# Decode cache tiles turned on VectorE, decode scores in one burst a sequence on 32x32 array tiles

## The chip, the cores and the metric

The kernel runs on one core of a Trainium2 chip. The metric is device time in microseconds of one execution, the median of several runs. All data are fp32.

## What is computed

The reference is one inference step of a two-layer decoder. Layer 0 is an RWKV-7 time mixing, layer 1 a multi-head latent attention. There is a prompt of 512 tokens and a decode batch of 8 sequences with one new token each. The change touches only the attention of layer 1, and in it the decode part: each of the 8 sequences has 8 heads that look at 2048 cached keys (16 pages of 128), which are stored as latents of 256 numbers and rotary keys of 64.

```python
def _attend_block(q_lat, q_pe, c_kv, k_pe, q_pos, k_pos):
    s = (jnp.einsum('bqhc,bkc->bhqk', q_lat, c_kv).astype(jnp.float32)
         + jnp.einsum('bqhr,bkr->bhqk', q_pe, k_pe).astype(jnp.float32)) * ATTN_SCALE
    s = jnp.where(k_pos[None, None, None, :] <= q_pos[None, None, :, None], s, -jnp.inf)
    p = jax.nn.softmax(s, axis=-1)
    return jnp.einsum('bhqk,bkc->bqhc', p.astype(c_kv.dtype), c_kv)
...
past_ckv = cache_kv_latent[page_table].reshape(DB, past_len, KV_LORA)
past_kpe = cache_k_rope[page_table].reshape(DB, past_len, QK_ROPE)
```

The product of queries with keys contracts over the latent, so the keys must lie with the latent on the partitions. The gather brings them with the key on the partitions, so they are turned on the way.

## The kernel before

The program is written by hand, engine by engine: one block each for SyncE (DMA queue), ScalarE (ACT), TensorE (PE), GpSimd (POOL) and VectorE (DVE). Every engine runs its instructions in the order in which they stand, and semaphores order the engines against each other. Nothing is scheduled by a planner.

The attention of layer 1 is one loop of 32 steps, `n`, with `s = n // 4` and `g = n % 4`. A step does two things that have nothing to do with each other but share the engines. For the **prompt** it treats head `s` and row tile `g` (128 query rows against `g + 1` key tiles of 128): `scores` (PE, L1629 and L1630, into the one bank `bk[:, 0]`), `row_max` (DVE, L2300 to L2302), `row_exp` (ACT, L908), `row_scale` (DVE, reciprocal L2307 and scaling L2308), `turn_rows` (PE, L1636), `rows_turned` (ACT, L914), `row_values` (PE, L1645), and `gate_head` (DVE, L2312) once a head. The scores of step n + 1 stand ahead of the rest of step n on PE and wait for the exp of step n.

For the **decode** part a step treats a quarter of sequence `s`, 4 of its 16 pages. `turn_cache` (PE, L1658 and L1661) turns 4 x 2 latent tiles and 2 tiles of rotary keys into PSUM (`pj`). `cache_turned` copies them out: ACT the latents to `KC` (L920), DVE the rotary keys to `KR` (L2318). One step later `cache_scores` (PE, L1677 and L1679) forms the products with the queries, four at a time on column tiles 128 rows high and 32 columns wide. Once a sequence, in the next sequence's steps, follow `decode_max` (DVE, L2322 and L2324), `decode_exp` (ACT, L925), `turn_weights` (PE, L1686), `weights_turned` (ACT, L930), `decode_values` (PE, L1695) and `values_stored` (DVE, L2328). An fp32 product is two PE instructions, a transpose one.

POOL gathers a sequence's cache (L1832 and L1835) into one of three buffers; the gather of sequence `s` waits until the values of `s - 3` are done. SyncE moves the rotary queries into a padded buffer ahead of the loop (L549), loads the output weights near its end (L552) and stores the result (L556). Ahead of the loop PE forms keys (L1604), values (L1613) and the latent queries (L1620, stored by ACT at L901). Behind it come the output projection (L1428) and, between its tiles, the rest of the decode part.

The order on PE in the loop, of which the change alters the lines that name the cache:

```python
for n in range(NSTEP):
    if n + 1 < NSTEP: scores(n + 1)
    if n >= 1: cache_scores(n - 1); row_values(n - 1)
    if s >= 1 and g == 2: turn_weights(s - 1)
    turn_rows(n); turn_cache(n)
    if s >= 1 and g == 3: decode_values(s - 1)
```

(written here on fewer lines than in the kernel.)

Of the kernel before, what the change touches and what calls it, by code (L numbers as in the profile page):

```python
# [26 lines left out]
ALU = mybir.AluOpType  # L27
ACT = mybir.ActivationFunctionType
AX_X = mybir.AxisListType.X

# [50 lines left out]
def build(nc, d, o):  # L81

    ctx = ExitStack()
    with ctx:
# [93 lines left out]

        def two(ap):

            return ap.rearrange("p (a n) -> p a n", a=2)
# [76 lines left out]
        KC = [x.rearrange("p (a k) -> p a k", a=2) for x in (ring[:, 2, 3072:4096], qag[:, 0:1024])]  # L258
        decg = decbuf[:, :, :, :].rearrange("p a b c -> p (a b c)")
        KR = [decg[:, 0:256], decg[:, 256:512]]  # L260
# [125 lines left out]
        s_sa1 = sem("attention_exp_done")  # L386
        s_sd2 = sem("attention_rows_scaled")
# [4 lines left out]
        s_kt = sem("cache_tiles_turned")  # L392
        s_kta = sem("cache_tiles_turned_by_act")
        s_ktd = sem("cache_tiles_turned_by_dve")
# [16 lines left out]
        s_qpd = sem("decode_q_rope_moved")  # L411
        s_do = sem("decode_output_done")
# [58 lines left out]
        def _(sp):  # L471
# [92 lines left out]
        def _(act):  # L564
# [351 lines left out]
            def cache_turned(n):  # L916
                act.wait_ge(s_kt, n + 1)
                if n >= 2:
                    act.wait_ge(s_ds, n - 1)
                mark(A(KC[n % 2], pj[:, 0, :, :], ACT.Identity), s_kta)  # L920

            def decode_exp(s):
                act.wait_ge(s_dsd, s + 1)
                act.wait_ge(s_dpt, s)
                mark(A(drow, pj[:, 1, 1, :], ACT.Exp, scale=SCALE, bias=nmx[:, 1:2], accum_out=den4[:, s:s + 1]), s_dsa)  # L925
# [6 lines left out]
            row_exp(0)  # L932
            for n in range(NSTEP):
# [25 lines left out]
        def _(pe):  # L959
# [688 lines left out]
            def turn_cache(n):  # L1648
                s, g = n // TT, n % TT
                v = s % 3  # L1650
                if g == 0:
                    pe.wait_ge(s_ck[v], 32 * (s // 3 + 1))
                pe.wait_ge(s_kta, n)
                pe.wait_ge(s_ktd, n)
                for k in range(4):
                    ks = slice(k * P, (k + 1) * P)
                    for a in range(2):
                        tr(pj[:, 0, a, ks], CK[v][:, 4 * g + k, a * P:(a + 1) * P], ident[:, :])  # L1658
                for k in range(2):
                    c0 = (4 * g + 2 * k) * ROPE  # L1660
                    last = tr(pj[:, 1, 0, k * P:(k + 1) * P], CRg[v][:, c0:c0 + P], ident[:, :])  # L1661
                last.then_inc(s_kt, 1)

            def cache_scores(n):

                s, g = n // TT, n % TT
                pe.wait_ge(s_kta, n + 1)
                pe.wait_ge(s_ktd, n + 1)
                if g == 0:
                    pe.wait_ge(s_dsa, s)  # L1670
                gs = slice(g * P, (g + 1) * P)
                for a in range(3):
                    for k in range(4):
                        ks = slice(k * P, (k + 1) * P)
                        out = pj[k * G32:k * G32 + H, 1, 1, gs]
                        if a < 2:
# [813 lines left out]
```

## Time and profile before

| what | us |
|---|---|
| median of 3 runs | 1071.62 |
| lowest and highest | 1068.67, 1071.75 |
| span of the profiled execution, first to last instruction | 1064.6 |
| attention loop, first scores to first tile of the output projection | 824 to 980 |

The profiled execution has its span only; 7.0 us of the median lie outside it. A page of the profile gives the busy time of the engines; PEld is PE's weight load, which overlaps its matmuls. A timeline row gives the start, the time from the first start to the last end of a run of like instructions, the engine, the line and the shapes. In brackets stands the idle time of the engine ahead of the row and the engine that ended it. Several matmuls are under way at once on PE, so the time of a row holds the latency of its last one.

### The profile page before, as it was taken

What the parts mean: (1) busy time and instruction counts of PE and PEld (TensorE: products, weight loads), DVE (VectorE), ACT (ScalarE), POOL (GpSimd) and SP (SyncE); (2) the same over time, 40 slices, a digit from 0 to 9 for tenths busy, and PEclk for the clock granted to TensorE, in tenths of its full rate; (3) what the DMA queues carried; (4) which work ended last, traced back from release to release, by engine and by line L of the source; (5) the groups of instructions that cost most, each with busy time, mean ns of one, the idle gap of its engine ahead of it and who ended that gap; (6) DMA issues with size and microseconds to landing.
All of it is one profiled execution on the core that took longest, in us unless ns stands there. A gap on an engine that the chain in (4) does not pass through costs nothing.

```text
span 1064.6 us, 24231 instructions
## 1 busy us (share of the span) xinstructions
PE 996.8 (94%) x10667; PEld 721.0 (68%) x10667; DVE 494.4 (46%) x968; ACT 342.6 (32%) x692; POOL 88.2 (8%) x146
## 2 busy tenths in 40 slices
PE   3789999999999999999999799999899999999996
PEld 1467767777776777767655477887675777776576
DVE  3974354553635454363555534575103554543105
ACT  2232333224233322323320334423223444453102
POOL 0011010011101011010100110000010001000101
PEclk9899999999999999999999899999999999999988
DMA  8602040220404022040162644017332223424002
GB/s 352 263 2 80 2 163 2 83 82 2 163 2 149 16 83 82 2 163 2 52 276 81 264 175 158 2 39 289 113 121 60 79 100 125 174 100 160 1 0 81
DMA packets 20137, 110.35 MB, mean 104 GB/s; under 512 B 7224, under 2 KB 11968, under 8 KB 13888
## 3 DMA queue, kind: packets, MB, share of 16 engines
q1 hardware_dynamic: 14144, 85.18, 21.4%
q0 software_dynamic: 2304, 20.97, 5.4%
q10 hardware_dynamic: 3584, 2.65, 0.8%
q8 instruction: 84, 1.38, 0.5%
q14 instruction: 21, 0.17, 0.0%
HBM read 102.27 MB, written 5.19 MB: 101 GB/s over the span
## 4 chain that ended last, share of the span: by engine, by line
PE 85%; DVE 7%; ACT 3%; DMA 2%; issue 2%; SPq 0%; ACTq 0%; DVEq 0%
PE pj L1038 21%; PE pj L1507 7%; PE pj L1428 6%; PE pj L1593 3%; PE pj L1279 3%; PE pj L1658 3%; PE bk L1149 2%; PE bk L967 2%; PE bk L1645 2%; PE bk L1155 2%; PE bk L1573 2%; PE pj L1448 2%; PE bk L1162 2%; DVE XM L1908 2%; PE pj L1677 2%
## 5 line engine op out<-in xcount | busy, mean ns | idle before, releaser
L1038 PE MATMUL pj<-XM,ring 128*128 128x260 f32 x992 | 251.7, 394 | 3.3 <-DVE R L1956 2.0
L1038 PEld LDWEIGHTS pj<-XM,ring 128*128 128x128 f32 x992 | 177.5, 190 | 40.2 <-issue 11.8
L1507 PE MATMUL pj<-R,ring 128*128 128x256 f32 (+1 forms) x352 | 78.3, 384 | 0.0
L1507 PEld LDWEIGHTS pj<-R,ring 128*128 128x128 f32 x352 | 66.6, 190 | 10.9 <-issue 0.9
L2016 DVE TENSOR_TENSOR arena<-arena,bk 128x512 f32<-128x512 f32 x40 | 27.5, 688 | 76.0 <-PE bk L1162 76.0
L676 ACT ACTIVATE ring<-bk 128x512 f32<-128x512 f32 x40 | 23.9, 597 | 106.7 <-PE bk L1155 106.4
L2011 DVE TENSOR_TENSOR arena<-bk,arena 128x512 f32<-128x512 f32 x40 | 27.7, 692 | 43.0 <-PE bk L1149 43.0
L1989 DVE TENSOR_TENSOR ring<-bk,arena 128x512 f32<-128x512 f32 x32 | 22.1, 689 | 35.0 <-PE bk L1104 34.4
L1279 PE MATMUL pj<-R,ring 128*128 128x512 f32 x64 | 32.4, 618 | 1.2 <-DMA ring<-in_w_out 1.2
L908 ACT ACTIVATE arena<-bk,arena 128x128 f32<-128x128 f32 (+3 forms) x32 | 16.9, 528 | 51.6 <-DVE arena L2302 51.6
L1162 PEld LDWEIGHTS bk<-arena,ring 64*64 64x64 f32 x1280 | 22.3, 134 | 15.6 <-issue 15.6
L1149 PEld LDWEIGHTS bk<-arena,ring 64*64 64x64 f32 x1280 | 22.3, 134 | 15.6 <-DVE arena L2016 10.1
L1908 DVE SCALAR_TENSOR_TENSOR XM<-R,vecs 128x520 f32<-128x520 f32 x48 | 32.6, 755 | 0.1
L1428 PE MATMUL pj<-XM,R 128*128 128x384 f32 (+1 forms) x128 | 32.3, 413 | 0.0
L1593 PE MATMUL pj<-arena,ring 128*128 128x260 f32 x144 | 31.8, 383 | 0.0
L1238 PEld LDWEIGHTS bk<-arena 64*64 64x64 f32 x224 | 10.9, 131 | 29.4 <-DVE arena L2044 19.1
L1593 PEld LDWEIGHTS pj<-arena,ring 128*128 128x128 f32 x144 | 27.3, 190 | 4.2
L1428 PE MATMUL pj<-XM,ring 128*128 128x384 f32 (+1 forms) x128 | 29.1, 384 | 0.8 <-DVE XM L2312 0.8
L1788 POOL TENSOR_SCALAR R<-R,vecs,arena 128x520 f32<-128x520 f32 x8 | 7.1, 888 | 262.0 <-ACT R L642 262.0
L1448 PE MATMUL pj<-R,ring 128*128 128x256 f32 x128 | 28.6, 380 | 0.0
L1149 PE MATMUL bk<-arena,ring 64*64 64x64 f32 x1280 | 27.8, 224 | 0.0
L1162 PE MATMUL bk<-arena,ring 64*64 64x64 f32 x1280 | 27.8, 224 | 0.0
(366 smaller groups left out, 1770.6 us busy)
## 6 DMA issues: line engine op xcount, KB each, us to landing
ring<-in_ada SPq DMA_DIRECT2D x10, 2048.0 KB, 8.9
ring<-in_w_in SPq DMA_DIRECT2D x8, 2048.0 KB, 7.3
XM<-in_ada SPq DMA_DIRECT2D x6, 2048.0 KB, 13.4
ring<-in_b_w_in SPq DMA_DIRECT2D x3, 2048.0 KB, 7.7
ring<-in_w_out SPq DMA_DIRECT2D x2, 2048.0 KB, 8.1
R<-in_xT SPq DMA_DIRECT2D x2, 1040.0 KB, 6.0
R<-in_xT SPq DMA_DIRECT2D x1, 2080.0 KB, 12.3
XM<-in_Sd SPq DMA_DIRECT2D x1, 2048.0 KB, 18.5
```

Source lines behind the costliest of these rows:

```text
L1038: last = mm(out, w[:, e, k, :], XM[:, e, k, a * HALF:(a + 1) * HALF], start=(k == 0), stop=(k == KT - 1))
L1149: last = mm(bk[x, cp, c], Mab[r, 2 * q + j, :], Tt[r, 2 * q + j, :], start=True, stop=True)
L1162: last = mm(bk[r, 2 + j, c], Tm[x, 2 * q + cp, :], Zt[x, 2 * q + cp, :], start=True, stop=True)
L1279: last = mm(pj[:, t // 2, t % 2, :], w[:, k, t * P:(t + 1) * P], R1[:, k, 0:T], start=(k == 0), stop=(k == KT - 1))
L1428: last = mm(pj[:, u // 2 % 2, u % 2, 0:c.stop - c.start], w[:, k, :], OG[:, k, c], start=(k == 0), stop=(k == KT - 1))
L1448: last = mm(pj[:, w // 2 % 2, w % 2, 0:T // 2], wt[:, k, :], R1[:, k, c], start=(k == 0), stop=(k == KT - 1))
L1507: last = mm(pj[:, v // 2 % 2, v % 2, 0:c.stop - c.start], w[:, k, e * P:(e + 1) * P], H1[:, k, c], start=(k == 0), stop=(k == KT - 1))
L1593: last = mm(pjs[(B_Q + u) % 2][:, a, :], w[:, k, u % 8 * P:(u % 8 + 1) * P], qa[:, k, a * HALF:(a + 1) * HALF], start=(k == 0), stop=(k == ...
L1658: tr(pj[:, 0, a, ks], CK[v][:, 4 * g + k, a * P:(a + 1) * P], ident[:, :])
L1908: mark(V.scalar_tensor_tensor(XM[:, dst, k, :], R2[:, k, :], vecs[:, V_MU + mu, k:k + 1], R1[:, k, :], ALU.mult, ALU.add), s_xm)
L2011: then(V.tensor_tensor(Zt.rearrange("p (q c) t -> p c q t", c=2), by_head(0), mask, ALU.mult), s_Ze)
L2016: mark(V.tensor_tensor(t4, t4, by_head(2), ALU.subtract), s_Te)
```

## The change

PE no longer turns the cache. DVE turns each quarter of a sequence with two instructions, which transpose every 32x32 block of the 128 partitions in its place (`turn_cache`, now in DVE's block). A block's partitions then hold 32 latent columns, and its free axis 32 keys, so each quarter of the partitions holds other keys. `KC` and `KR` have four buffers, one for each quarter of the sequence, of which two lie where the value weights `UV` were; `UV` is loaded again after the last scores.

The scores of a sequence are formed once, in step `g == 3`, by `decode_products`: 8 blocks of the latent and 2 of the rotary part, times 4 quarters of the sequence, times 4 quarters of the partitions. Each is a product on one 32x32 tile of the array, 8 queries wide and 128 keys long, and the four row quarters write four banks of `pj`. For that the queries must lie on all four quarters of the partitions: SyncE spreads them with 16 DMAs for the rotary part beside 2 for the padded buffer, and 16 for the latent part, ahead of the first burst. `decode_max` reduces over four banks, and `decode_exp` reads them in another order.

The row scale goes from DVE to ACT; DVE keeps the reciprocal. `turn_weights` and `decode_values` move one step ahead. PE waits for the last decode exp ahead of the output projection, and for the second load of `UV`.

```diff
+        decode_scores = pj[:, :, :, 0:P].rearrange("p a b x -> p (a b) x")
...
-        KC = [x.rearrange("p (a k) -> p a k", a=2) for x in (ring[:, 2, 3072:4096], qag[:, 0:1024])]
+        R2u = R2g[:, 4 * N:4 * N + 2048]
+        KC = [x.rearrange("p (b t k) -> p b t k", b=2 * TT, t=4)
+              for x in (R2u[:, 0:1024], R2u[:, 1024:2048], ring[:, 2, 3072:4096], qag[:, 0:1024])]
+        KR = [ckvT[:, i // 2, (i % 2) * 256:(i % 2) * 256 + 256].rearrange("p (b t k) -> p b t k", b=2, t=4) for i in range(4)]
...
             for hp in range(2):
-                for e in range(2):
-                    sp.dma_start(qz[e * ROPE:(e + 1) * ROPE, e, hp:H:2, :], QP[hp * ROPE:(hp + 1) * ROPE, :, T:N]).then_inc(s_qpd, 16)
+                sp.dma_start(qz[0:ROPE, 0, hp:H:2, :], QP[hp * ROPE:(hp + 1) * ROPE, :, T:N]).then_inc(s_qpd, 16)
+                for rb in range(2):
+                    r0 = hp * ROPE + rb * G32
+                    for q in range(4):
+                        sp.dma_start(qr4[q * G32:(q + 1) * G32, rb, hp:H:2, :], QP[r0:r0 + G32, :, T:N]).then_inc(s_qpd, 16)
+            sp.wait_ge(s_ba, B_L + 1)
+            for b in range(4):
+                for q in range(4):
+                    sp.dma_start(q4[q * G32:(q + 1) * G32, b:2 * TT:4, :, :], qlat[b * G32:(b + 1) * G32, :, :, :]).then_inc(s_q4, 16)
             for i in range(2):
                 sp.wait_ge(s_dv, NS - 2 + i)
                 sp.dma_start(WO[i], d["b_w_out"][i]).then_inc(s_bw[i], 16)
+            sp.wait_ge(s_ds, NS)
+            sp.dma_start(UV, d["uv"]).then_inc(s_uv, 16)
...
+            def row_scale(n):
+                w = (n % TT + 1) * P
+                act.wait_ge(s_rc, n + 1)
+                mark(A(PNs[n % 2][:, 0:w], PNs[n % 2][:, 0:w], ACT.Copy, scale=mx[:, 1:2]), s_sd2)
...
                 rows_turned(n)
-                cache_turned(n)
+                if n + 1 < NSTEP:
+                    row_scale(n + 1)
...
+            def decode_products(s):
+
+                pe.wait_ge(s_ktd, 4 * s + 4)
+                pe.wait_ge(s_dsa, s)
+                for b in range(2 * TT + 2):
+                    for j in range(4):
+                        for q in range(4):
+                            r, out = slice(q * G32, (q + 1) * G32), pj[j * G32:j * G32 + H, q // 2, q % 2, 0:P]
+                            if b < 2 * TT:
+                                last = mm(out, q4[r, b, :, s], KC[j][r, b, :, :], start=(b == 0), stop=False)
+                            else:
+                                last = mm(out, qr4[r, b - 2 * TT, :, s], KR[j][r, b - 2 * TT, :, :], start=False, stop=(b == 2 * TT + 1))
                 last.then_inc(s_ds, 1)
...
                 if n + 1 < NSTEP:
                     scores(n + 1)
-                if n == 1:
-                    pe.wait_ge(s_qpd, 64)
-                if n >= 1:
-                    cache_scores(n - 1)
+                if g == 3:
+                    if s == 0:
+                        pe.wait_ge(s_qpd, 288)
+                        pe.wait_ge(s_q4, 256)
+                    decode_products(s)
                 if n >= 1:
                     row_values(n - 1)
-                if s >= 1 and g == 2:
+                if s >= 1 and g == 1:
                     turn_weights(s - 1)
                 turn_rows(n)
-                turn_cache(n)
-                if s >= 1 and g == 3:
+                if s >= 1 and g == 2:
                     decode_values(s - 1)
-            cache_scores(NSTEP - 1)
             row_values(NSTEP - 1)
             pe.wait_ge(s_pog, H)
+            pe.wait_ge(s_dsa, NS)
...
+            def turn_cache(n):
+                s, g = n // TT, n % TT
+                if g == 0:
+                    dve.wait_ge(s_ck[s % 3], 32 * (s // 3 + 1))
+                    dve.wait_ge(s_ds, s)
+                ts = slice(4 * g, 4 * g + 4)
+                mark(V.transpose(KC[g], CK[s % 3][:, ts, :].rearrange("p t (b k) -> p b t k", k=G32)))
+                mark(V.transpose(KR[g], CR[s % 3][:, ts, :].rearrange("p t (b k) -> p b t k", k=G32)), s_ktd)
...
                 if n + 1 < NSTEP:
-                    row_scale(n + 1)
-                cache_turned(n)
+                    turn_cache(n + 1)
+                    row_reciprocal(n + 1)
                 if s >= 1 and g == 3:
                     values_stored(s - 1)
+            decode_max(NS - 1)
             gate_head(H - 1)
-            decode_max(NS - 1)
```

## Rows read from the trace of the kernel before

**Rows 1.** The page: span, busy share of the engines, the chain that ended last.

```profile
...
span 1064.6 us, 24231 instructions
...
PE 996.8 (94%) x10667; PEld 721.0 (68%) x10667; DVE 494.4 (46%) x968; ACT 342.6 (32%) x692; POOL 88.2 (8%) x146
...
PE 85%; DVE 7%; ACT 3%; DMA 2%; issue 2%; SPq 0%; ACTq 0%; DVEq 0%
...
```

**Rows 2.** Table of stretches: us, busy us (instructions) by engine, PEclk, DMA share, GB/s.

```profile
...
824.00:843.00 19.00, 16.79 (x153) 13.08 (x154) 8.42 (x28) 7.70 (x18) 0.94 (x1) 0.84 0.30 111
...
881.00:900.00 19.00, 18.33 (x222) 13.71 (x218) 9.61 (x28) 9.12 (x20) 1.87 (x2) 1.00 0.37 141
...
```

**Rows 3.** Timeline of PE, 893 to 914: start, us, engine, line, operation, out<-in, count.

```profile
...
894.57 0.39 PE L1629 MATMUL bk<-XM 128*128 128x128 f32 x2
...
895.84 0.63 PE L1677 MATMUL pj<-ring,arena 128*8 128x128 f32 x16 [0.67 <-ACT ring L920]
...
899.01 1.91 PE L1695 MATMUL bk<-ring,arena 128*8 128x256 f32 x32
...
902.70 0.97 PEld L1645 LDWEIGHTS bk<-arena,XM 128*128 128x128 f32 x8 [0.22 <-issue]
...
903.80 1.04 PE L1658 MATMUL pj<-ident,ring 128*128 128x128 f32 x8
...
904.67 0.38 PE L1661 MATMUL pj<-ident,ring 128*128 128x128 f32 x2
...
906.73 0.40 PE L1679 MATMUL pj<-decbuf,arena 128*8 128x128 f32 x8
...
908.69 1.02 PE L1629 MATMUL bk<-XM 128*128 128x512 f32 x2
...
913.69 0.39 PE L1629 MATMUL bk<-XM 128*128 128x128 f32 x2
...
```

**Rows 4.** Timeline of PE, 300 to 301.5: a burst on 64x64 tiles; its page group.

```profile
...
300.66 0.69 PE L1149 MATMUL bk<-arena,ring 64*64 64x64 f32 x32
...
L1149 PE MATMUL bk<-arena,ring 64*64 64x64 f32 x1280 | 27.8, 224 | 0.0
...
```

**Rows 5.** Groups by line: shapes, count, busy us, mean ns, idle before and its releasers.

```profile
...
L2318 DVE COPY decbuf<-pj 128x256 f32<-128x256 f32 x32 | 13.6, 425 | 23.2 <-PE pj L1661 22.3
...
L2301 DVE TENSOR_REDUCE arena<-bk 128x1 f32<-128x512 f32 x8 | 5.5, 692 | 0.3
...
L2308 DVE TENSOR_SCALAR arena<-arena 128x512 f32<-128x512 f32 x8 | 3.9, 488 | 0.3
...
L2308 DVE TENSOR_SCALAR arena<-arena 128x128 f32<-128x128 f32 x8 | 2.3, 288 | 0.3
...
L1952 DVE TENSOR_TENSOR_SCAN R<-arena,R 128x520 f32<-128x520 f32 x8 | 9.9, 1242 | 4.1 <-ACT R L642 3.9
...
```

**Rows 6.** Timeline of DVE and ACT in the same stretch.

```profile
...
903.96 0.69 DVE L2312 TENSOR_TENSOR XM<-bk,XM 128x512 f32<-128x512 f32 x1
...
910.61 0.30 DVE L2300 TENSOR_TENSOR bk<-bk,arena 128x128 f32<-128x128 f32 x1 [1.24 <-PE bk L1630]
...
911.67 0.15 DVE L2302 TENSOR_SCALAR arena<-arena 128x1 f32<-128x1 f32 x1
...
911.86 0.69 ACT L908 ACTIVATE arena<-bk,arena 128x512 f32<-128x512 f32 x1 [1.95 <-DVE arena L2302]
...
912.74 0.16 DVE L2307 RECIPROCAL arena<-arena 128x1 f32<-128x1 f32 x1 [0.91 <-ACT arena L908]
...
```

**Rows 7.** Timeline, 800 to 842: SyncE's queue and the fifth scores.

```profile
...
814.82 2.69 SPq L549 DMA_DIRECT2D arena<-R  x4
...
838.91 0.39 PE L1629 MATMUL bk<-XM 128*128 128x128 f32 x2
...
```

**Rows 8.** DMA issues from 780 us: queue, count, KB each, median us to landing.

```profile
...
R<-in_b_w_out SPq DMA_DIRECT2D x1, 2048.0 KB, 8.7
...
arena<-R SPq DMA_DIRECT2D x4, 8.0 KB, 1.9
...
```

More of the change, by code:

```diff
@@ L29 @@
 AX_X = mybir.AxisListType.X
+AX_XY = mybir.AxisListType.XY
 P = 128
@@ L411, in build @@
         s_qpd = sem("decode_q_rope_moved")
+        s_q4 = sem("decode_queries_spread")
         s_do = sem("decode_output_done")
@@ L924, in decode_exp @@
                 act.wait_ge(s_dpt, s)
-                mark(A(drow, pj[:, 1, 1, :], ACT.Exp, scale=SCALE, bias=nmx[:, 1:2], accum_out=den4[:, s:s + 1]), s_dsa)
+                mark(A(drow.rearrange("p (t b k) -> p b t k", t=4, b=4), decode_scores.rearrange("p b (t k) -> p b t k", t=4),
+                       ACT.Exp, scale=SCALE, bias=nmx[:, 1:2], accum_out=den4[:, s:s + 1]), s_dsa)
             def weights_turned(s):
@@ L932, in _ @@
             row_exp(0)
+            row_scale(0)
             for n in range(NSTEP):
@@ L1646, in row_values @@
                 last.then_inc(s_po, 1)
[L1648 to L1676, printed above, removed]
-                            mm(out, qlat[:, a, :, s], KC[n % 2][:, a, ks], start=(a == 0), stop=False)
-                        else:
-                            last = mm(out, qz[:, k % 2, :, s], KR[n % 2][:, (k // 2) * P:(k // 2 + 1) * P], start=False, stop=True)
+            def decode_products(s):
[9 more added lines that the diff above has]
+                                last = mm(out, qr4[r, b - 2 * TT, :, s], KR[j][r, b - 2 * TT, :, :], start=False, stop=(b == 2 * TT + 1))
                 last.then_inc(s_ds, 1)
@@ L1694, in decode_values @@
                         q = slice(j * G32, j * G32 + H)
-                        last = mm(bk[q, 3, 0:KVL], prT[:, i, q], CK[v][:, 4 * i + j, :], start=(i == 0), stop=(i == 3))
+                        last = mm(bk[q, 3, 0:KVL], prT[:, i, q], CK[v][:, 4 * j + i, :], start=(i == 0), stop=(i == 3))
                 last.then_inc(s_dv, 1)
@@ L1759, in _ @@
             pe.wait_ge(s_dvd, 2)
+            pe.wait_ge(s_uv, 32)
             for h in range(H):
@@ L2302, in row_max, with row_reciprocal @@
                 then(V.tensor_scalar(nmx[:, 0:1], mx[:, 0:1], -SCALE, None, ALU.mult), s_sd1)
-            def row_scale(n):
-                w = (n % TT + 1) * P
+            def row_reciprocal(n):
                 dve.wait_ge(s_sa1, n + 1)
-                then(V.reciprocal(mx[:, 1:2], den[:, 0:1]))
-                then(V.tensor_scalar(PNs[n % 2][:, 0:w], PNs[n % 2][:, 0:w], mx[:, 1:2], None, ALU.mult), s_sd2)
+                then(V.reciprocal(mx[:, 1:2], den[:, 0:1]), s_rc)
             def gate_head(h):
@@ L2312, in gate_head @@
                 then(V.tensor_tensor(OG[:, h, 0:T], bk[:, 2, :], GATE[:, h, 0:T], ALU.mult), s_pog)
[L2314 to L2318 removed]
+            def turn_cache(n):
[6 more added lines that the diff above has]
+                mark(V.transpose(KR[g], CR[s % 3][:, ts, :].rearrange("p t (b k) -> p b t k", k=G32)), s_ktd)
             def decode_max(s):
[L2321 to L2322 removed]
+                dve.wait_ge(s_ds, s + 1)
+                then(V.tensor_reduce(m4[:, s:s + 1], decode_scores, AX_XY, ALU.max))
                 dve.wait_ge(s_dsa, s)
@@ L2357, in _ @@
             row_max(0)
-            row_scale(0)
+            dve.wait_ge(s_bm, B_L + 1)
+            turn_cache(0)
+            row_reciprocal(0)
             for n in range(NSTEP):
```

22 lines of the change are left out of this document (5 added, 17 removed).

## The prediction

> **What bounds the kernel now.** I read the page's head first: the span is 1064.6 us, TensorE (PE) is busy for 94% of it and holds 85% of the chain that ended last [rows 1]. That is a mean over many stages, so the second view is the table of stretches, cut to the attention loop that the change touches. From 881 to 900 us PE is busy 18.33 of 19.00 us at the full clock, VectorE (DVE) 9.61 and ScalarE (ACT) 9.12 [rows 2]. The loop is bound by PE, and only a shorter PE stream, or shorter waits of PE, can shorten it. The third view is the timeline of one sequence, four loop steps: the same scores instruction starts at 894.57 and at 913.69 [rows 3], so a sequence takes 19.12 us, and eight of them are about 153 us of the span. The rest of the kernel is untouched.
>
> Where PE's time goes in a step, from the same rows: eight cache transposes take 1.04 us from first start to last end and two more 0.38; without the last one's latency that is about 0.11 us each, 1.10 a step. The 16 and 8 score products take 0.63 and 0.40, of which about 0.65 is stream. Around them PE waits for ACT's copy of the turned tiles (0.67 before the products) and 0.22 of issue before the row values [rows 3]. So cache work is 4 x 1.75 = 7.0 us of PE's stream in a sequence, plus some 2 us of waits.
>
> **What is removed and added on PE.** Removed: those 7.0 us and the wait for ACT's 128x1024 copy. Added: one burst a sequence, 10 x 4 x 4 = 160 fp32 products. An fp32 product is two instructions here (8 products of a step are the 16 of the row), so 320 of 128 columns. Its price stands nowhere in the trace of before, since no 32x32 tile runs there. From below: a full-array instruction of 128 columns costs 0.11 us; four column tiles of the same length finish 16 in 0.63 us, (0.63 - 0.27) / 15 = 24 ns each, where the latency 0.27 is that of the pair of transposes, 0.38 - 0.11 [rows 3], and four 64x64 tiles of 64 columns finish 32 in 0.69, (0.69 - 0.22) / 31 = 15 ns each [rows 4]. Both are the full array's time shared by four, so tiles overlap completely as far as the trace goes. If sixteen do too, an instruction costs 0.11 / 16 = 6.9 ns and the burst 2.2 us, with the last one's latency 2.45. From above: if only four tiles run at once, 320 x 27 ns = 8.7, with latency 9.0. I take 2.8, close to the low end, because both rows with tiles scale in full; the 0.35 over the floor is for filling sixteen tiles and the change of tile form.
>
> **DVE.** Removed a step: the 128x256 copy (0.425) and the row scale (0.29 to 0.49) [rows 5]. Added: a transpose of 128x1024 and one of 128x256. No DVE transpose is in the trace. From below, the SBUF to SBUF row scale runs at (488 - 288) / 384 = 0.52 ns an element, which gives 0.76 + 0.35 = 1.1 us. From above, the slowest form per element, the scan of 128x520 in 1242 ns, is 2.4 ns an element: 2.45 + 0.61 = 3.06. Reduce and copy run at (692 - 425) / 256 = 1.04 ns an element: 1.22 + 0.42 = **1.64 us**. I take that one; a transpose reads every element once, as they do.
>
> **ACT.** It loses the 1.02 us copy and gains the row scale, at most the 0.69 of an exp of the same shape [rows 6]. It gets shorter at every width but the largest, where it stays under the removed copy, and it was half idle: nothing on the path. The scale now waits for DVE's reciprocal, which stands behind the cache transpose; only the row transposes wait for it, and they are not in the loop of waits below.
>
> **The loop after the change.** With PE lighter (13 us of stream a sequence: scores 4.4, row values 2.6, turns 1.6, decode values 1.7, products 2.8) and DVE at some 13.5, neither is full, and the hand-offs set the period. I follow DVE's order through one sequence, in legs that each start with a row maximum.
> - Second row tile: maximum 0.95 (1.21 at 512 keys from 910.61 to 911.82 [rows 6], 0.13 less for each 128 keys fewer), the decode maximum 0.94 (0.69 and 0.15 and their hand-offs), gate_head 0.73, transposes 1.64, reciprocal 0.2. All on DVE: 4.4.
> - Third: maximum 1.08, exp 0.77 (0.88 at 512 keys to the next engine's start, from 911.86 to 912.74 [rows 6]), scores of 512 keys 1.92 (908.69 to 910.61 [rows 3, 6]), longer than DVE's 1.84 beside them: 3.8.
> - Fourth: maximum 1.21 and transposes 1.64, until the burst may start, since it waits for all four cache tiles: 2.9. PE's decode values of 1.91 [rows 3] lie beside it.
> - First of the next sequence: the burst, then the next cache tile's transposes, which wait for it because the turned tiles have one buffer each, then reciprocal 0.2 and the copy of the values, 0.43 as for the 128x256 copy: burst + 2.3.
>
> Sum: 13.4 + burst. To it I add the 0.22 of issue that PE shows before the row values of every step, 0.9 a sequence. With 2.8 that is **17.1 us against 19.12**, 2.0 saved, 16 in eight sequences. The two cache steps that the old loop runs after the last scores are balanced by the burst at the end of the new one, so head and tail of the loop I leave as they are, but for the DMAs.
>
> **The other edits.** SyncE issues 34 small DMAs for the spread queries where it issued 4. Those 4 took 2.69 us from 814.82, 0.67 each [rows 7]. At that price the 18 for the rotary part end at 826.7, and the 16 for the latent part, which stand behind them and behind ACT's last projection, at 837.4; with 1.9 us to landing [rows 8] they are there at 839. The first burst stands behind the fifth scores, which ran at 838.91 before [rows 7]; it would now come at about the same time, since at the start of the loop PE's clock is not full (0.84 from 824 to 843 [rows 2]). Between 0 and 3 us, once: I take 1.5. The value weights are loaded again, 1 MB behind two loads of 2 MB of which the last needs 8.7 us [rows 8]: half of that after them, over 20 us before their use; cover lost, it would cost that half, 4.4. SyncE's wait for the last burst holds only that load and the outputs. The new wait of PE for the last decode exp lies beside the last row values and gate_head; uncovered it costs under 0.9. The cache gathers are released a step earlier: they stay hidden.
>
> Total: 16 - 1.5 = 14.5. The median 1071.62 is 7.0 over the profiled span; I take 14.5 from the median: **1057**.
>
> **The rivals.**
> - **The burst is not sixteen tiles wide (slower).** Place: the burst, once a sequence; DVE's next transposes and all behind them wait for it. It decides from 19.12 - 0.9 - 13.4 - 0.2 = 4.6 us, 14 ns an instruction. At the 15 ns of the 64x64 row: 5.1 with latency, 19.4 a sequence, 1075. At four tiles at once: 9.0, 23.3 a sequence, 1107. For it: the trace has never had more than four tiles in flight, and a sixteen-wide round needs many more instructions looked at ahead. Against: four-tile rows show no loss at all. Chance 0.22, more of it near 1075. The Trainium skill (TensorE: Matmul & The Clock Gate, Part 1) states a floor of about 25 ns from start to start however short a matmul is; by it the burst would be 8.0 us and the time near 1100. The 64x64 row's 15 ns speaks against it, and I give it no more than a part of this chance.
> - **DVE's transposes cost 3.06 us a step (slower).** Legs one, three and four grow by 1.42 each and the second by 0.57, 4.8 a sequence, 39 in all: 1096. For it: nothing shows the price. Chance 0.08.
> - **They cost 1.1 us (faster).** Legs one, three and four shrink by 0.54: 1.6 a sequence, 1044. Chance 0.10.
> - **The clock.** From 824 to 843 us the granted clock is 0.84 [rows 2], a mixture of PE's two levels, 2.4 and 1.2 GHz, right behind short products with much waiting; the new loop has more waits in it. At 1.2 GHz the 13 us of PE's stream take twice as long. Against: the stretch from 881 keeps 1.00 [rows 2] although PE waits in every step. Chance 0.04, near 1085, some sequences at the lower level.
>
> **How the numbers follow.** My forecast, 1050 to 1066 by its bounds (burst 2.45 to 3.5, DMAs 0 to 3, issue gaps 0.5 to 1.5 a sequence), has 0.56. Two in ten may be left out: from the fast transposes' 1045 below to 1080 above, which takes in the near part of the first rival. A measurement of this kernel tells some 0.3%, 3.2 us, from no change. Faster: the forecast, the fast transposes, little else: 0.65. Same: the first rival about its deciding point: 0.10. Slower: 0.25.
>
> **What would show it.** In the changed profile: the burst's 320 instructions from first start to last end (2.5 to 3.1 right, over 4.6 wrong); the 128x1024 transpose at 1.2 us; a period of about 17.1 us between equal scores; the reciprocal waiting behind the transpose but PE waiting mostly for DVE; the spread queries landing near 839 us; a full clock in the loop. The prediction is wrong if the burst or the transposes cost twice, or if the legs overlap more or less than I let them.

## The result, and the profile after

The changed kernel takes 1122.57 us (median of 4 runs, 1120.88 to 1125.41) against 1070.77 (1068.67 to 1071.75) of the kernel before beside it: the ratio is 1.0493, 95% interval 1.0473 to 1.0513. It is 52 us slower, where 14.5 us faster was predicted, and it lies outside the range.

The profile's page after, and the line of the instruction queue from the page of the kernel before [rows 1 for the rest]:

```profile
span 1121.6 us, 27073 instructions
...
PE 1003.6 (89%) x12139; PEld 714.8 (64%) x12139; DVE 515.1 (46%) x968; ACT 327.1 (29%) x692; POOL 88.4 (8%) x146
...
q8 instruction: 96, 1.57, 0.6%
...
PE 80%; DVE 8%; issue 6%; DMA 3%; ACT 2%; SPq 1%; ACTq 0%; DVEq 0%
```

```profile
q8 instruction: 84, 1.38, 0.5%
```

PE's share falls from 94% to 89%, and "issue", time in which an engine waits for nothing that the profile shows, goes from 2% to 6% of the chain. The q8 line (packets, MB) is how PE's instructions come: 1.57 MB in 96 packets is 16 KB a packet, and 2 x 12139 products and weight loads in 96 packets are 253 instructions each. From here on a page is such a packet of instructions: 128 products with their loads. A product here is one matmul instruction; the 160 fp32 products of the prediction are 320 of them.

One burst in the timeline of PE after (start, us, engine, line, operation, tiles, count; in brackets the idle time before, with its releaser):

```profile
919.00 0.49 PE L1647 MATMUL bk<-XM 128*128 128x128 f32 x2
919.33 0.39 PE L1648 MATMUL bk<-arena,R 128*128 128x128 f32 x2
919.64 0.32 PE L1675 MATMUL pj<-R,decbuf 32*8 32x128 f32 x8
...
919.84 0.29 PE L1675 MATMUL pj<-arena,decbuf 32*8 32x128 f32 x4
919.95 0.50 PE L1675 MATMUL pj<-R,decbuf 32*8 32x128 f32 x10
...
923.16 0.27 PE L1675 MATMUL pj<-ring,decbuf 32*8 32x128 f32 x1 [1.03 <-issue]
...
924.54 0.45 PE L1677 MATMUL pj<-arena 32*8 32x128 f32 x17
929.10 1.26 PE L1677 MATMUL pj<-arena 32*8 32x128 f32 x41 [4.10 <-issue]
930.28 1.01 PE L1663 MATMUL bk<-arena,XM 128*128 128x128 f32 x3
...
946.79 0.49 PE L1647 MATMUL bk<-XM 128*128 128x128 f32 x2
```

The same scores start at 919.00 and at 946.79: a sequence of 27.8 us, against 19.12 before [rows 3]. The burst goes from 919.64 to 930.36. Its 320 products run for 5.0 us of that; in the rest PE stands still twice, waiting for issue. Without the last latency of 0.27 the products up to the first pause, 151 from 919.64 to 922.13, start 14.8 ns apart, and those between the pauses, 923.16 to 925.00, 12.4. The latter are exactly 128, one page. The rate is not even: the first 32, two for each of the sixteen tiles, start from 919.64 to 919.86, 7 ns apart, about the forecast's 6.9; only from the 33rd on, at 919.95, do the products start further apart. In the eight bursts (6.57, 7.19, 11.54, 10.71, 10.27, 10.00, 8.91 and 9.90 us, 75.1 in all) the pauses move forward from one to the next by some 21 products, as borders of pages do when a sequence has a little over three pages; the table of stretches agrees: 222 products in a stretch of one sequence before [rows 2], less 40 transposes and 96 score products, and 320 more, are 406, or 3.2 pages.

The longest waits of PE and DVE after (waiting line, releaser, us in all, times, longest):

```profile
PE pj L1675 <- issue: 19.8, 7, 4.6
...
PE pj L1677 <- issue: 12.8, 3, 4.9
...
DVE R L2317 <- PE pj L1677: 59.7, 7, 10.8
```

The ten pauses are 32.6 us, and 35.3 from one product's start to the next. The trace ties them to the pages: each of the ten ends 1.2 to 1.6 us after a packet of q8 has been moved. DVE's transposes wait 59.7 us for the bursts. The second thing that the pauses do stands in the table of stretches (us, busy us (instructions) by engine, PEclk, DMA share, GB/s):

```profile
824.00:843.00 19.00, 14.90 (x59) 9.70 (x58) 7.66 (x19) 4.54 (x13) 0.94 (x1) 0.64 0.41 126
...
919.60:928.00 8.40, 4.36 (x280) 3.22 (x280) 0.74 (x3) 1.02 (x3) 1.65 (x2) 1.00 0.81 304
928.00:934.80 6.80, 5.70 (x58) 4.72 (x58) 2.31 (x5) 0.89 (x2) 0.00 (x0) 0.50 0.05 17
```

Behind the long pause the granted clock is 0.50, the level of 1.2 GHz, for 6.8 us, in which PE does the row values and the next products at half speed. In all the clock is at 0.50 for 61 us of the loop, the first 17 of them at its start, against 6 before, where the stretch from 881 kept 1.00 [rows 2].

What was priced well stands in the groups (count, busy us, mean ns) and on SyncE's queue:

```profile
L2318 DVE STREAM_TRANSPOSE arena<-ring 128x256 f32<-128x256 f32 x32 | 12.9, 402 | 0.0
L2317 DVE STREAM_TRANSPOSE R<-ring 128x1024 f32<-128x1024 f32 x10 | 12.5, 1245 | 40.0 <-PE pj L1677 39.8
...
L935 ACT ACTIVATE arena<-arena 128x512 f32<-128x512 f32 x8 | 5.8, 722 | 3.9 <-DVE arena L2305 3.9
```

```profile
820.13 5.16 SPq L559 DMA_DIRECT2D arena<-R  x8
...
826.01 6.51 SPq L559 DMA_DIRECT2D arena<-R  x8
832.57 10.78 SPq L563 DMA_DIRECT2D decbuf<-arena  x16
```

### The profile page after: what moved, and what is told of

Its sections match the earlier page's. It is cut to its first block, busy times and chain, and to the rows that moved or that the text cites. A ratio compares the mean times of both kernels' runs of the same rounds, so it can differ in the third digit from the quotient of the medians.

```text
span 1121.6 us, 27073 instructions
## 1 busy us (share of the span) xinstructions
PE 1003.6 (89%) x12139; PEld 714.8 (64%) x12139; DVE 515.1 (46%) x968; ACT 327.1 (29%) x692; POOL 88.4 (8%) x146
## 3 DMA queue, kind: packets, MB, share of 16 engines
q8 instruction: 96, 1.57, 0.6%
## 4 chain that ended last, share of the span: by engine, by line
PE 80%; DVE 8%; issue 6%; DMA 3%; ACT 2%; SPq 1%; ACTq 0%; DVEq 0%
PE pj L1056 20%; PE pj L1525 7%; PE pj L1446 5%; PE pj L1611 3%; PE pj L1675 3%; PE pj L1297 3%; PE pj L1466 2%; PE bk L1167 2%; PE bk L985 2%; PE bk L1173 2%; DMA XM<-in_ada 2%; PE bk L1591 2%; PE bk L1180 2%; PE bk L1647 2%; PE bk L1663 1%
## 5 line engine op out<-in xcount | busy, mean ns | idle before, releaser
L1675 PE MATMUL pj<-R,decbuf 32*8 32x128 f32 x1024 | 31.0, 287 | 14.7 <-issue 14.1
L1647 PE MATMUL bk<-XM 128*128 128x128 f32 (+3 forms) x64 | 29.3, 544 | 15.2 <-ACT arena L924 15.2
L1663 PEld LDWEIGHTS bk<-arena,XM 128*128 128x128 f32 x160 | 28.3, 244 | 17.5 <-issue 12.8
L930 ACT ACTIVATE arena<-bk 128x128 f32<-128x128 f32 (+3 forms) x32 | 13.8, 433 | 85.2 <-PE bk L1654 85.2
L1611 PE MATMUL pj<-arena,ring 128*128 128x260 f32 x144 | 34.8, 408 | 0.0
L1663 PE MATMUL bk<-arena,XM 128*128 128x128 f32 x160 | 31.2, 337 | 3.8 <-issue 3.1
L1675 PE MATMUL pj<-ring,decbuf 32*8 32x128 f32 x512 | 29.3, 289 | 4.9 <-issue 4.9
L1907 DVE SCALAR_TENSOR_TENSOR XM<-R,vecs 128x520 f32<-128x520 f32 x48 | 32.6, 752 | 1.1 <-PE bk L1028 1.0
L1446 PE MATMUL pj<-XM,R 128*128 128x384 f32 (+1 forms) x128 | 32.6, 415 | 0.0
L1675 PEld LDWEIGHTS pj<-R,decbuf 32*8 32x8 f32 x1024 | 18.9, 92 | 21.0 <-issue 16.9
```

The source lines that it names most:

```text
L1446: last = mm(pj[:, u // 2 % 2, u % 2, 0:c.stop - c.start], w[:, k, :], OG[:, k, c], start=(k == 0), stop=(k == KT - 1))
L1611: last = mm(pjs[(B_Q + u) % 2][:, a, :], w[:, k, u % 8 * P:(u % 8 + 1) * P], qa[:, k, a * HALF:(a + 1) * HALF], start=(k == 0), stop=(k == ...
L1647: mm(bk[:, 0, 0:w], QN[:, h, qs], KN[:, h, 0:w], start=True, stop=False)
L1663: last = mm(bk[:, 2, q * P:(q + 1) * P], VN[:, b, h * P:(h + 1) * P], PTb[:, b, :], start=(b == 0), stop=(b == q))
L1675: last = mm(out, q4[r, b, :, s], KC[j][r, b, :, :], start=(b == 0), stop=False)
L1907: mark(V.scalar_tensor_tensor(XM[:, dst, k, :], R2[:, k, :], vecs[:, V_MU + mu, k:k + 1], R1[:, k, :], ALU.mult, ALU.add), s_xm)
```

## The experiments

The loop, from the first scores to the first product of the output projection, is the measure below: 156.0 us before (824.0 to 980.0), 208.8 after (828.1 to 1036.9). All else of the span is alike in both but for its head, which is 4 us longer after; e8 and e12, which don't touch the head, have it longer too, so that belongs to the profiled execution of the kernel before, not to the change. The times of e3, e4, e7 and e8 are medians of 4, 4, 6 and 12 runs; the other experiments ran once, and a few us between two of those tell nothing.

**e1: a burst of a fifth.** Three theories are named from here on. FEED: PE isn't given its instructions fast enough. ARRAY: the sixteen tiles don't run at once. REST: the new order of waits.

```diff
-                for b in range(2 * TT + 2):
+                for b in (0, 2 * TT + 1):
```

> Leaves out 8 of the burst's 10 blocks (all latent blocks but the first, and the first rotary block), so 64 instructions a sequence instead of 320; everything else as in the changed kernel. FEED theory (PE is not fed fast enough: after the first 64 queued instructions of a burst it starts one only every 16.5 ns, and pages of 256 instructions come late, which also lets the clock fall): the burst takes under 1 us without a pause, the period comes to the 15 us of my legs (13.4 + 0.9 + 0.7), the time to 1035 to 1050, the loop keeps the full clock. REST theory (the new order of waits is what costs, whatever the burst): the period stays over 20 us and the time over 1085.

It took 1039.91 us. Two sequences and one burst in the timeline of PE:

```profile
871.95 0.49 PE L1647 MATMUL bk<-XM 128*128 128x128 f32 x2
...
888.86 0.32 PE L1675 MATMUL pj<-R,decbuf 32*8 32x128 f32 x8
...
889.16 0.74 PE L1677 MATMUL pj<-arena 32*8 32x128 f32 x32
...
902.80 0.49 PE L1647 MATMUL bk<-XM 128*128 128x128 f32 x2
```

Two sequences take 30.85 us, 15.4 each, with a burst of 1.04 (888.86 to 889.90) and no pause. 15.4 - 1.04 = 14.4 is all but the burst; the prediction's legs and issue gaps gave 14.3. REST falls. The loop is 129.8 us, of which the eight bursts are 8.3: **121.5 us without bursts**. The burst that costs no more than the kernel before is then (156.0 - 121.5) / 8 = 4.3 us.

**e2: a quarter of the columns.** All 320 products, each with 32 columns for 128.

```diff
-... pj[j * G32:j * G32 + H, q // 2, q % 2, 0:P]
+... pj[j * G32:j * G32 + H, q // 2, q % 2, 0:G32]
-... mm(out, q4[r, b, :, s], KC[j][r, b, :, :], ...
+... mm(out, q4[r, b, :, s], KC[j][r, b, 0, :], ...
...
```

> Each product of the burst takes 32 keys instead of 128 (the other scores are left out): the same 320 instructions, a quarter of the array's work. FEED: the burst still takes 4.5 to 5 us of stream and pauses of some 4 us; the time stays within 15 us of the changed kernel, 1107 to 1125. ARRAY theory (sixteen tiles do not run at once, the array's own time makes the burst long): the stream falls to about 1.3 us, the pauses go, the time falls under 1075.

It took 1122.67 us, as the changed kernel. A burst's two pauses:

```profile
897.76 0.22 PE L1675 MATMUL pj<-R,decbuf 32*8 32x32 f32 x2 [1.69 <-issue]
...
903.97 0.34 PE L1677 MATMUL pj<-arena 32*8 32x32 f32 x19 [4.83 <-issue]
```

The 128 products from 897.76 end at 899.14, 9.0 ns from start to start at a granted clock of 0.50; but the next page comes only at 903.97. Over the eight bursts the stream is 26.8 us for 39.8 of the changed kernel, which FEED had not expected, and the pauses are 40.8 for 35.3, so part of what the faster products gain is lost again: the bursts take 67.6 us for 75.1. The loop is 206.3 us for 208.8, with 93 us of it at a clock of 0.50 for 61. A quarter of the columns leaves the time where it was; the number of instructions, which is the same, decides.

**e3 and e7: two bursts of 160.** The first two of four column groups in the second step, the others in the fourth.

```diff
-                    for j in range(4):
+                    for j in (g - 1, g):
...
-                if g == 3:
+                if g == 1 or g == 3:
```

> The same products in two bursts of 160 instructions, for the first two quarters of a sequence in its second step and for the other two in its fourth; result complete. FEED: each half streams in about 2.4 us; half as many instructions in a row meet a page border half as often, so the pauses shrink from 4.4 to 1 to 2 us a sequence; time 1085 to 1105. ARRAY: no pause depends on the burst's length, the stream sums to the same, time within 8 us of the changed kernel. REST: within 8 us as well.

1081.86 us, ratio 1.0112 (1.0079 to 1.0145): four fifths of the loss is gone, 3 us below the range expected, with the same instructions and the same result. In front of its first half burst PE stood for 6.8 us, until the spread queries were there; e7 does both halves of the first sequence in its fourth step.

```diff
-                if g == 1 or g == 3:
-                    if n == 1:
-                        pe.wait_ge(s_qpd, 288)
-                        pe.wait_ge(s_q4, 256)
+                if n == 3:
+                    pe.wait_ge(s_qpd, 288)
+                    pe.wait_ge(s_q4, 256)
+                    decode_products(s, 1)
+                if g == 3 or (g == 1 and s >= 1):
```

> The changed kernel with its burst cut in two: 160 instructions in the second step of a sequence and 160 in the fourth; only the first sequence has both in its fourth step, so that none waits for the spread queries. The whole result is computed. FEED: a page of 256 instructions has the length of most of a step in which to come, the halves take 2.5 us each with pauses under 1 us on the mean, a sequence takes 18 to 19 us where the kernel before takes 19.1, and the whole 1066 to 1076, about the kernel before, since the instructions themselves (some 800 a sequence with their loads) are still all there. REST: if the order of waits costs the time, cutting the burst gains nothing, over 1100.

1078.91 us, ratio 1.0081 (1.0065 to 1.0098), 3 us more than the upper end of what was expected. One half:

```profile
915.95 2.00 PE L1675 MATMUL pj<-R,decbuf 32*8 32x128 f32 x128 [1.09 <-DVE arena L2320]
917.71 0.68 PE L1677 MATMUL pj<-arena 32*8 32x128 f32 x32
```

2.44 us, 13.6 ns a product: eight tiles at once, 0.11 / 8. (The halves that run beside a gather take some 15.5.) From the third sequence on it takes 18.9 us for the 19.12 of before. What it loses lies at the start of the loop, where the first two sequences take 38.4 us against 32.4, see below, and in the last one, 30.3 for 28.0.

**e4: four bursts of 80**, one column group in each step.

```diff
-                    for j in range(4):
+                    for j in (g,):
...
-                if g == 3:
...
+                decode_products(s, g)
```

> The same products in four bursts of 80 instructions, one a step, each on four tiles (one column group, four row groups); result complete. Four tiles at once make the array the limit: 80 x 27 ns = 2.2 us a step, 8.7 us a sequence against 4.9 in one burst. FEED: nearly no pauses, full clock, time 1070 to 1095 although PE streams nearly 4 us more a sequence. ARRAY: slower than the changed kernel, over 1130. REST: over 1110.

1125.98 us, ratio 1.0532 (1.0499 to 1.0564). FEED's 1070 to 1095 is missed, and the time lies where REST had it, which e1 has excluded. It is no evidence on FEED either way, since the edit made a wait of its own.

```profile
PE pj L1675 <- ACT arena L940: 20.0, 7, 2.9
```

The products of a sequence's first step overwrite the scores that ScalarE's decode exp still reads, so PE waits for it, 2.9 us a sequence; the first product also waits once for the spread queries, 10.7 us. It shows one more rate: a burst of 80 over four tiles runs at some 27 ns a product, 0.11 / 4.

**e5: the products alone.** The kernel before, with 640 products of 32 and then 640 of 128 columns behind PE's last work.

```diff
+            pe.wait_ge(s_res, 4 * KT)
+            for w in (G32, P):
+                for b in range(20):
+                    for j in range(4):
+                        for q in range(4):
+                            r = slice(q * G32, (q + 1) * G32)
+                            mm(pj[j * G32:j * G32 + H, q // 2, q % 2, 0:w], ident[r, 0:H], ones[r, 0:w], start=True, stop=True)
```

> The kernel before, with a stream added on TensorE behind its last products and waiting for nothing but them: 320 products on 32x32 tiles in the burst's order (row group, then column group, changing with every product), first with 32 columns, then 320 with 128 columns, 640 instructions each with its weight load. It isolates what TensorE takes per small product when nothing else is in its way. FEED (TensorE is not given instructions fast enough): both parts take the same time per instruction after the first ones, 16 ns at best and on the mean more, since the pages of instructions come late: 256 instructions with their weight loads between 5 and 8 us each, 25 us or more for all 1280; the width makes no difference. ARRAY (sixteen tiles don't run at once): the part with 128 columns takes up to four times that with 32 columns, which could be down to 7 ns an instruction. Total time: 1072 plus the stream's length, so 1090 to 1110 by FEED.

(The expectation counts 320 fp32 products in each part, which are 640 here.) 1104.39 us. The timeline falls into pages by itself:

```profile
1070.74 1.37 PE L1778 MATMUL pj<-ones,ident 32*8 32x32 f32 x128 [2.36 <-issue]
1074.22 1.37 PE L1778 MATMUL pj<-ones,ident 32*8 32x32 f32 x128 [2.10 <-issue]
...
1085.72 2.64 PE L1778 MATMUL pj<-ones,ident 32*8 32x128 f32 x128 [2.06 <-issue]
1089.20 2.65 PE L1778 MATMUL pj<-ones,ident 32*8 32x128 f32 x128 [0.83 <-issue]
```

With nothing else to do, PE gets a page of 128 products every 3.48 us at best (1070.74 to 1074.22, 1085.72 to 1089.20) and every 4.0 at worst, whether it works on it for 1.37 us or for 2.64. This is FEED by itself: 27 ns a product at best. The expectation put a page at 5 to 8 us, which is too much here. Inside a page 32 columns take (1.37 - 0.24) / 127 = 8.9 ns a product and 128 columns 17.5, at a granted clock of 0.50 throughout, so there the width does count, against what FEED was made to say.

**e6 and e10: half the products, twice the columns.** 160 products of 256 columns; in e6 on eight tiles, in e10 on sixteen.

```diff
-                    for j in range(4):
+                    for j in range(2):
-... pj[j * G32:j * G32 + H, q // 2, q % 2, 0:P]
+... pj[j * G32:j * G32 + H, q // 2, q % 2, 0:2 * P]
...
```

and in e10 further

```diff
-... pj[j * G32:j * G32 + H, q // 2, q % 2, 0:2 * P]
+... pj[(j + 2 * (b % 2)) * G32:(j + 2 * (b % 2)) * G32 + H, q // 2, q % 2, 0:2 * P]
```

> The changed kernel with bursts of half as many instructions, each with twice the columns (256 for 128), so that the columns that pass the array stay the same. It leaves out the scores of the last two column groups' own tokens and its weights come from other tiles; the waits are those of the changed kernel. FEED: the number of instructions decides, so the burst has 160 instructions, loses most of its pauses (under 1.5 us a sequence on the mean), and lies between 2.5 us (16 ns each) and 5 us (eight tiles at once); a sequence takes 17.5 to 19.5 us and the kernel 1060 to 1085. ARRAY or REST (columns, or the new order of the waits, decide): the burst and the time stay near the changed kernel's, over 1110.

> The kernel of e6 (160 instructions of 256 columns) with the even and the odd blocks of features in column groups of their own, so that sixteen tiles take part instead of eight. It leaves out the same scores as e6, and the sum of the two halves of each. ARRAY by number: the rate stays at the 27 ns of eight tiles, the burst at 4.5 us and the kernel at 1070 to 1080. Otherwise, sixteen tiles at once: 220 / 16 = 13.8 ns an instruction, the burst 2.2 to 2.8 us, which is the price that the prediction gave it, and the time near the predicted one, 1055 to 1065.

1076.16 and 1073.47 us. One burst of e6, one of e10 (count, ns shortest, median and longest, first and last start), and the scores at both ends of e10's sequence in the timeline of PE:

```profile
L1677 PE MATMUL pj<-R,decbuf x128: 373/374/385, 884.2 to 887.5; 32*8 32x256 f32 x128
L1679 PE MATMUL pj<-arena x32: 373/374/375, 887.7 to 888.4; 32*8 32x256 f32 x32
```

```profile
L1677 PE MATMUL pj<-R,decbuf x128: 374/374/387, 882.1 to 884.6; 32*8 32x256 f32 x128
L1679 PE MATMUL pj<-arena x32: 374/374/384, 884.4 to 885.2; 32*8 32x256 f32 x32
```

```profile
881.44 0.49 PE L1649 MATMUL bk<-XM 128*128 128x128 f32 x2
...
898.44 0.49 PE L1649 MATMUL bk<-XM 128*128 128x128 f32 x2
```

With 160 products, seven of eight bursts have no pause over 0.4 us, and a sequence, from the third to the seventh, takes 18.7 us on the mean in e6 and 17.2 in e10. So 46 us of the loss are gone with half the instructions and the same columns: FEED. The tiles answer in between: the burst is 4.5 us on eight tiles, 3.5 on sixteen, 19.5 ns a product where full sharing would be 13.8. e10's 17.2 us a sequence is what the prediction gave its own kernel, 17.1, and still the whole is not faster: its first two sequences take 4.7 us longer than before, and the last one, into which a late page of 3.1 falls with the clock behind it, takes 35.0 for 28.0.

**e9: the burst in another order**, the column group changing fastest.

```diff
-                    for j in range(4):
-                        for q in range(4):
+                    for q in range(4):
+                        for j in range(4):
```

> The changed kernel with the burst's products in another order: of the sixteen tiles the column group changes with every product and the row group after four, where the changed kernel has it the other way round. Same instructions, same result. Without pauses the changed kernel's burst runs at 13 to 15 ns an instruction at the full clock, twice the 6.9 ns of sixteen tiles; bursts over eight tiles run at 13.75, over four at 27.5. ARRAY by order (instructions behind each other for the same columns hold each other up): the rate between the pauses falls to 7 to 10 ns. ARRAY by number (no more than some eight tiles' worth run at once, in whatever order): 13 to 15 ns again. FEED: the time hardly changes by either, 1105 to 1125, since the pages of instructions come no earlier; a faster stream only makes the pauses longer.

1126.14 us, one microsecond over the expectation, and no faster inside:

```profile
922.87 0.26 PE L1675 MATMUL pj<-arena,decbuf 32*8 32x128 f32 x1 [1.31 <-issue]
...
929.35 1.26 PE L1677 MATMUL pj<-arena 32*8 32x128 f32 x41 [4.31 <-issue]
```

The 128 products from 922.87 start some 14 ns apart (the last one ends at 925.04; the granted clock falls to 0.50 on the way), and those ahead of the pause, at the full clock, 14.8 as in the changed kernel. The order of the tiles is not what keeps sixteen of them from full speed.

**e11 and e12: without the later cache gathers**, in the changed kernel and, as the control, in the kernel before (five of eight sequences then work on older tiles).

```diff
-            for s_ in range(3, NS):
-                pool.wait_ge(s_dv, s_ - 2)
-                gather_latents(s_)
-                gather_keys(s_)
...
```

> The changed kernel without the cache gathers of the last five sequences: these work on the tiles of the first three, so five of eight outputs of the cache part are of other data; all instructions of TensorE are there. It asks why a page of 256 instructions takes 5.7 to 5.9 us from one pause to the next in this loop, where the stream of e5, with the DMA engines nearly idle, takes 3.4 to 4.0. In the changed kernel each gather runs beside a burst. If the gathers hold up the pages (TRAFFIC): pages of 3.4 to 3.6 us in the bursts, pauses of 1 to 2.4 us, a sequence 22 to 24 us for 27, the time 1085 to 1105. If they don't (the fetch itself is late in this loop): pauses as before, the time 1115 to 1126.

> The same gathers left out of the kernel before (five sequences work on other data), as the control for e11: in the loop of before TensorE has no pauses for instructions and is busy at the full clock, so the time stays within 0.3% of the kernel before, 1068 to 1074, by either theory.

e11 took 1105.14 us, e12 1070.59, against 1071.60 of the kernel before beside them. The sequence of e11 that answers to the one shown of after, and then the DMA queues of after in its long pause, 923 to 930 us (packets, MB, share of 16 engines):

```profile
908.92 0.49 PE L1647 MATMUL bk<-XM 128*128 128x128 f32 x2
...
912.91 0.26 PE L1675 MATMUL pj<-ring,decbuf 32*8 32x128 f32 x1 [1.18 <-issue]
...
916.66 0.84 PE L1677 MATMUL pj<-arena 32*8 32x128 f32 x41 [1.91 <-issue]
...
932.02 0.49 PE L1647 MATMUL bk<-XM 128*128 128x128 f32 x2
```

```profile
q0 software_dynamic: 254, 2.08, 70.9%
q8 instruction: 1, 0.02, 0.8%
```

Without the gather the page takes 3.75 us (912.91 to 916.66) for 5.94 (923.16 to 929.10), and the sequence 23.1 us for 27.8. The gather of the next cache tiles is released just ahead of the burst and keeps the DMA engines 71% busy while the one page that PE waits for has to come through. The trace shows where the time goes. The DMA queues of after from 923.2 to 926.7 us and in the 0.1 us behind that, then those of e11 from 914.0 to 914.1:

```profile
q0 software_dynamic: 101, 1.46, 98.0%
```

```profile
...
q8 instruction: 1, 0.02, 59.5%
```

```profile
q8 instruction: 1, 0.02, 68.9%
```

The next page's packet starts 3.60 us after the first product of the page before it (923.16 to 926.76), without the gather 1.14 (912.91 to 914.05); once started it takes about 1 us in both. So the gather delays the start of the packet, not its transfer. Traffic makes up some 17 us of the 52; the kernel before, which does not wait for pages, doesn't notice it.

**e8: the row scale alone**, on ScalarE in the kernel before.

```diff
+            def row_scale(n):
+                w = (n % TT + 1) * P
+                act.wait_ge(s_bz, n + 2)
+                mark(A(PNs[n % 2][:, 0:w], PNs[n % 2][:, 0:w], ACT.Copy, scale=mx[:, 1:2]), s_sd2)
...
-                then(V.reciprocal(mx[:, 1:2], den[:, 0:1]))
-                then(V.tensor_scalar(PNs[n % 2][:, 0:w], PNs[n % 2][:, 0:w], mx[:, 1:2], None, ALU.mult), s_sd2)
+                then(V.reciprocal(mx[:, 1:2], den[:, 0:1]), s_bz)
```

> One part of the change alone, in the kernel before: the rows of weights are scaled by ScalarE with VectorE's reciprocal, instead of by VectorE. Theory of the prediction: it costs nothing, since it takes at most 0.72 us on an engine that was half idle, and TensorE's transposes that wait for it come later; it frees 0.3 to 0.5 us of VectorE a step, which was not the bound either: 1068 to 1075, within 0.3% of the kernel before. REST (the new hand-off from VectorE to ScalarE and on to TensorE is on the path): about 0.3 us a step over 32 steps, 1080 or more.

1071.13 us, ratio 1.0006 (0.9988 to 1.0024): that part of the change takes and gives nothing.

## Why the prediction was wrong

**The step that failed is the price of the burst**, 2.8 us with bounds 2.45 to 9.0. It measured 9.4 on the mean, for two reasons that both lie in that term.

The first is the one that the first rival names. The products start 12 to 15 ns apart at the full clock, not 6.9: the row of the 64x64 burst [rows 4], with its 15 ns, was the nearest row and close to what came, and I chose the end that scaled it on to sixteen tiles. That its price fits may be chance, since it has four tiles of another form. Sixteen tiles do run at once, for the first 32 products of a stretch, 7 ns apart; the forecast's price holds for these and no further. Over a longer stretch eight tiles share the array in full (13.6 ns, e7), and sixteen gain a tenth at most on that with 128 columns (12.3 to 12.9 without a gather beside them, e11) and some 1.3 times with 256 (e6 against e10). What holds them there stays open; the order of the tiles is excluded by e9, and instructions alone, of 32 columns, start some 9 ns apart (e2). With the 5.0 us of stream alone the loop would be 121.5 + 8 x 5.0 = 161 us, 5 more than before: the first rival's 1075.

The second is in no rival: the page. The trace of before could have shown the place, since it lists q8 and the instruction count, but no row of it has a wait for a page of this length, as a sequence there has 1.7 pages in 19.12 us. 320 products in one place are 2.5 pages; in a steady stream a page follows another after 3.5 us at the earliest (e5) and after 5.9 beside a gather, while PE is through with it in 1.6. The Trainium skill (Runtime: NRT & Kernel Launch, Instruction fetch mechanics) says that instructions come in blocks of 256 and that fetching the next while one runs hides it mostly; the block agrees with the q8 line, the hiding does not hold for products of 9 to 15 ns.

The sum of the loop: forecast 156.0 - 14.5 = 141.5 us, measured 208.8, so 67.3 are to be found. All but the bursts: 121.5 by e1 where the forecast has 141.5 - 22.4 = 119.1, 2.4 more. The bursts' stream: 75.1 - 35.3 = 39.8 for 22.4, 17.4 more. Their pauses: 35.3. What is left, 12.2, is the rest of the loop at half the clock (61 us at 1.2 GHz, 23 in e1). That assignment of the last term is worked out by what is left and not shown by a run of its own.

**The other steps.** PE as the bound, and the period as the thing to watch, were right. DVE's transposes were taken at 1.22 and 0.42 us and took 1.245 and 0.402; both rivals on them fall. The legs were 14.3 with their gaps and measured 14.4 in e1, 14.2 in e6 (18.7 - 4.5), 13.7 in e10 (17.2 - 3.5). The DMAs of the spread queries cost 0.65 to 0.67 us each as the old four did [rows 7], and end at 843.35 us, 6 later than I had them, of which 4 are the longer head; the first burst, at 845.89, was released by DVE, so the 1.5 us for them were not lost. ScalarE's row scale takes 0.39 to 0.72 us, a little over the bound of 0.69, and costs nothing (e8). The reload of the value weights cost nothing either: the tail behind the loop is 84.7 us in both.

**Left out of the sum**: the start of the loop. The forecast took 2.0 us off each of eight sequences, but the first two had only 32.4 us before, less than two of 17.1. They took 37.3, in e10 37.0, which is 3 us more than two of its later ones, and in e1, with its short bursts, 32.1. The granted clock was 0.64 in the row above, which starts 4 us ahead of the loop, against 0.84 before [rows 2]; the cache transposes that kept PE busy between the short first scores are gone, and it waits there instead. That this is why the clock is low there is argued from the rows, not shown by a run. That, and the stretches behind the pauses, is the mechanism of the fourth rival, to which I gave 0.04 and which I looked for as something of its own; here it came with the waits.

**The point of decision** was put at 4.6 us a burst and is 4.3 by e1. The sign of the result hung on 1.8 us between the price taken and that point, inside bounds of 2.45 to 9.0 us. With bounds that wide on both sides of it, 0.22 for the rival was too little; but the rival by itself, 1075, is only a small part of the loss.

## What to carry to other kernels

Count instructions, not only columns: where a change packs hundreds of small products into one place, divide them by the instructions that a packet of the instruction queue holds, and compare the time in which the engine uses up a page with the time in which one comes. Spread such products over the loop (e3 and e7 brought back 41 and 44 of 52 us by that alone), make each one wider, and keep large transfers away from the place. And where a price lies between two bounds with the point of decision between them, prefer the nearest row that was measured to its extrapolation: here it would have been the better price, though not the right time.

## What the runs showed of the hardware

- PE's pages of instructions (16 KB, 128 products with their loads) came every 3.5 to 4.0 us in a stream with nothing beside it (e5), and after 5.9 with the DMA engines 71% busy with a gather. The packet itself took about 1 us either way; beside the gather it started 3.60 us after the first product of the page before, without it 1.14.
- The first 32 products on sixteen 32x32 tiles, two for each, started 7 ns apart at the full clock; later ones did not keep that up.
- Products on 32x32 tiles with 32 columns started some 9 ns apart at the granted clock of 0.50 (e2, e5), and 8.4 at 1.00 in e2's page from 949.52 to 950.78. The Trainium skill (TensorE: Matmul & The Clock Gate, Part 1) has a floor of about 25 ns; these rows go under it.
- At the full clock products of 128 columns ran at some 27 ns on four tiles, 13.6 on eight (some 15.5 beside a gather) and 12 to 15 on sixteen; of 256 columns at 26 on eight and 19.5 on sixteen. At 0.50 those of 128 columns on sixteen tiles ran at 17.5 (e5).
- Behind a pause of 4.1 us for instructions the granted clock stood at 0.50, the level of 1.2 GHz, from 928.0 to 934.8, so that the late page was paid for twice.
